# All taps of a depthwise convolution on VectorE for the second column group, with LayerNorm's reciprocal root by Ln and Exp

## What was changed

The diagonal matmuls of group 1 and their weights are gone, and all 31 taps of both groups are VectorE's. The first KH = 10 taps of the channel chunks 0 and 1 go to accumulators in the buffer of hidden activations (`head`), as the convolution's own accumulators share memory with the input of the `z` stage; taps are so issued between the `z` units. For new tokens, the sum over their history (the new positions hold zeros) is computed in the first down phase, and the four new positions are added by `sample_new` behind the `z` units. LN_AT moves group 1's LayerNorm two blocks later in the down phase, with the last tile's shift and output inside the output projection; the root and reciprocal become Ln and Exp with a scale of -0.5 on ScalarE.

```diff
-CV = (0, 2)
-
-LN_AT = (4, 2)
+KH = 10
+
+LN_AT = (4, 4)
...
-DSEQ_PE = (down_seq(0, 0) + cv_seq(0) + q_seq(0) + down_seq(0, 1) + cv_seq(1) + [("o", b, h) for b in BLOCKS[0] for h in range(2)]
+DSEQ_PE = (down_seq(0, 0) + q_seq(0) + down_seq(0, 1) + [("o", b, h) for b in BLOCKS[0] for h in range(2)]
            + q_seq(1) + down_seq(1, 0) + [("o", b, h) for b in BLOCKS[1] for h in range(2)] + down_seq(1, 1))
...
-        sprod = h32[:, o:o + NSS * DSEQ * CONV_W].rearrange("p (s i k) -> p s i k", i=DSEQ, k=CONV_W)
+        sprod = qbuf[:, :, :].rearrange("p g n -> p (g n)").bitcast(F32)[:, 0:NSS * DSEQ * CONV_W].rearrange("p (s i k) -> p s i k", i=DSEQ, k=CONV_W)
+        head = [h32[:, HMAX // 2 + c * NP[1]:HMAX // 2 + (c + 1) * NP[1]] for c in range(2)]
+        assert HMAX // 2 + 2 * NP[1] <= 8 * HMAX // 2
         o += 2 * HMAX
         ssums_t = [h32[:, o + i * NPS:o + (i + 1) * NPS] for i in range(2)]
         o += 2 * NPS
-        sacc = h32[:, o:o + 4 * ST].rearrange("p (c n) -> p c n", n=ST)
-        assert o + 4 * ST <= JC * HMAX // 2
+        assert o <= JC * HMAX // 2
+        sacc = usext[:, :, :, :].rearrange("p c s n -> p (c s n)").bitcast(F32).rearrange("p (c n) -> p c n", c=4)[:, :, 0:ST]
...
-        conv_order = [(G, c, k) for G in range(2) for p in (0, 2) for k in range(4 * CV[G], CONV_W) for c in (p, p + 1)]
+        conv_order = [(G, c, k) for G in range(2) for p in (0, 2) for k in range(0, CONV_W) for c in (p, p + 1)]
         v_cv = sig("v_cv", conv_order)
         v_hist = sig("v_hist", range(4))
         v_hp = sig("v_hp", range(2))
         v_sum = sig("v_sum", [(G, g, k) for G in range(2) for g in range(4) for k in (("p", "s") if G else ("p",))])
...
                     transpose(("d1", 15 + c))
-            conv(1)
             for i, b in enumerate(BLOCKS[0]):
...
             def ln_std(G, t):
                 N = TILES[G][t][1]
                 e.wait_ge(v_ln.s, v_ln.at((G, t, 0)))
-                e.activation(out=ln_rstd[:, 0:N], in_=ln_rstd[:, 0:N], func=AF.Sqrt).then_inc(a_std.s, 1)
+                e.activation(out=ln_rstd[:, 0:N], in_=ln_rstd[:, 0:N], func=AF.Ln).then_inc(a_ln.s, 1)
+                e.wait_ge(a_ln.s, a_ln.at((G, t)))
+                e.activation(out=ln_rstd[:, 0:N], in_=ln_rstd[:, 0:N], func=AF.Exp, scale=-0.5).then_inc(a_std.s, 1)
 
...
             def ln_second(i):
 
-                if i == 1:
+                if i == 3:
                     ln_copies(1, 0)
-                elif i == 2:
+                elif i == 4:
                     ln_mean(1, 0)
                     ln_copies(1, 1)
                     ln_std(1, 0)
-                elif i == 3:
+                elif i == 5:
                     ln_mean(1, 1)
                     ln_copies(1, 2)
                     ln_std(1, 1)
-                elif i == 4:
+                elif i == 6:
                     ln_out(1, 0)
-                elif i == 5:
                     ln_mean(1, 2)
+                elif i == 7:
                     ln_std(1, 2)
                     ln_out(1, 1)
-                elif i == 7:
-                    ln_out(1, 2)
 
...
                     store_y(BLOCKS[0][-1])
+                    ln_out(1, 2)
                 deviation(("out", b))
...
-                    e.scalar_tensor_tensor(out=usext[:, c, :, CH:CH + DSEQ], in0=seqs(th[:, Np:N]), scalar=1.0, in1=seqs(ah[:, Np:N]), op0=ALU.add, op1=ALU.mult)
...
                     G, c, k = pending["conv"].pop(0)
                     Np = NP[G]
-                    acc = c32[G][:, c, 0:Np]
-                    if (G, k) == (0, 0):
-
-                        e.wait_ge(pe_u.s, pe_u.at(z_units(0)[-1]))
-                        e.wait_ge(v_un.s, v_un.at(("z", 0, c, 1)))
+                    early = c < 2 and k < KH
+                    acc = head[c][:, 0:Np] if early else c32[G][:, c, 0:Np]
+                    was = head[c][:, 0:Np] if c < 2 and k <= KH else acc
+                    if (c < 2 and k == KH) or (c >= 2 and k == 0):
+                        e.wait_ge(pe_u.s, pe_u.at(z_units(G)[-1]))
+                    if k == 0:
+                        e.wait_ge(v_un.s, v_un.at(("z", G, c, len(TILES[G]) - 1)))
                         e.tensor_scalar(out=acc, in0=ubuf[:, c, 0:Np], scalar1=cc(C_WDW + c * CONV_W), scalar2=cc(C_BDW + c), op0=ALU.mult, op1=ALU.add).then_inc(v_cv.s, 1)
                         continue
-                    if k == 4 * CV[G]:
-
-                        e.wait_ge(a_cv.s, a_cv.at(("c", G, c, len(TILES[G]) - 1)))
-                    else:
-                        e.wait_ge(v_cv.s, v_cv.at((G, c, k - 1)))
-                    ins = e.scalar_tensor_tensor(out=acc, in0=ubuf[:, c, k:k + Np], scalar=cc(C_WDW + c * CONV_W + k), in1=acc, op0=ALU.mult, op1=ALU.add)
+                    e.wait_ge(v_cv.s, v_cv.at((G, c, k - 1)))
+                    ins = e.scalar_tensor_tensor(out=acc, in0=ubuf[:, c, k:k + Np], scalar=cc(C_WDW + c * CONV_W + k), in1=was, op0=ALU.mult, op1=ALU.add)
                     ins.then_inc(v_cv.s, 1)
 
...
-            def sample_conv(c):
+            def sample_history(c):
 
                 if c:
                     e.wait_ge(v_sc.s, v_sc.at((c - 1, 1)))
@@ -1021,10 +984,23 @@
                 e.tensor_tensor(out=sprod, in0=windows, in1=taps.unsqueeze(1).unsqueeze(1).broadcast_to([128, NSS, DSEQ, CONV_W]), op=ALU.mult).then_inc(v_sc.s, 1)
                 e.wait_ge(v_sc.s, v_sc.at((c, 0)))
                 e.tensor_reduce(out=seqs(sacc[:, c, :]), in_=sprod, op=ALU.add, axis=mybir.AxisListType.X).then_inc(v_sc.s, 1)
-
-            def sample_bias(c):
                 e.wait_ge(v_sc.s, v_sc.at((c, 1)))
-                e.tensor_scalar(out=c32[1][:, c, NP[1]:NG[1]], in0=sacc[:, c, :], scalar1=cc(C_BDW + c), scalar2=None, op0=ALU.add)
+                e.tensor_scalar(out=sacc[:, c, :], in0=sacc[:, c, :], scalar1=cc(C_BDW + c), scalar2=None, op0=ALU.add).then_inc(v_sc.s, 1)
+
+            def sample_new(m):
+
+                for c in range(4):
+                    w = cc(C_WDW + c * CONV_W + CONV_W - 1 - m)
+                    new, acc = seqs(usnew[:, c, :]), seqs(sacc[:, c, :])
+                    if m == 3:
+                        e.wait_ge(v_sc.s, v_sc.at((c, 2)))
+                        e.wait_ge(v_un.s, v_un.at(("z", 1, c, 2)))
+                    else:
+                        e.wait_ge(v_sn.s, v_sn.at((m + 1, c)))
+                    if m:
+                        e.scalar_tensor_tensor(out=acc[:, :, m:DSEQ], in0=new[:, :, 0:DSEQ - m], scalar=w, in1=acc[:, :, m:DSEQ], op0=ALU.mult, op1=ALU.add).then_inc(v_sn.s, 1)
+                    else:
+                        e.scalar_tensor_tensor(out=seqs(c32[1][:, c, NP[1]:NG[1]]), in0=new, scalar=w, in1=acc, op0=ALU.mult, op1=ALU.add)
 
...
-            def ln_inverse(G, t):
+            def ln_prod(G, t):
                 N = TILES[G][t][1]
                 e.wait_ge(a_std.s, a_std.at((G, t)))
-                e.reciprocal(out=ln_rstd[:, 0:N], in_=ln_rstd[:, 0:N]).then_inc(v_ln.s, 1)
-                e.wait_ge(v_ln.s, v_ln.at((G, t, 1)))
                 e.tensor_tensor(out=ln_mr[:, 0:N], in0=psg[t % 2][:, 0:N], in1=ln_rstd[:, 0:N], op=ALU.mult).then_inc(v_ln.s, 1)
 
...
             def beside_first(n):
 
-                if n < 8:
-                    conv(3 - n % 2)
+                if n < 6:
+                    conv(3 - n % 2 if n < 5 else len(pending["conv"]))
                 if n == 7:
-                    conv(len(pending["conv"]))
                     history()
...
             def beside_second(n):
 
-                if n < 4:
-                    conv(3 - n % 2 if n < 3 else len(pending["conv"]))
-                elif n == 6:
+                if n < 7:
+                    conv(3 - n % 2 if n < 6 else len(pending["conv"]))
+                elif n == 10:
                     ln_var(1, 0)
-                elif n == 7:
-                    ln_inverse(1, 0)
-                elif n == 8:
+                elif n == 11:
+                    ln_prod(1, 0)
                     ln_scale(1, 0)
-                elif n == 9:
+                elif n == 12:
+                    ln_shift(1, 0)
                     ln_var(1, 1)
-                    ln_shift(1, 0)
-                elif n == 10:
-                    ln_inverse(1, 1)
-                elif n == 11:
+                elif n == 13:
+                    ln_prod(1, 1)
                     ln_scale(1, 1)
-                elif n == 12:
+                elif n == 14:
+                    ln_shift(1, 1)
                     ln_var(1, 2)
-                    ln_shift(1, 1)
-                elif n == 13:
-                    ln_inverse(1, 2)
-                elif n == 14:
+                elif n == 15:
+                    ln_prod(1, 2)
                     ln_scale(1, 2)
-                elif n == 15:
-                    ln_shift(1, 2)
 
...
+                    if (f, G) == (0, 0) and n % 4 == 2:
+                        sample_history(n // 4)
...
+                    if G == 0 and i < 7:
```

(65 more changed lines are left out.)

24 lines of the change are left out of this document (4 added, 20 removed).

## The computation

```python
def layernorm(x, g, b):
    xf = x.astype(jnp.float32)
    mu = jnp.mean(xf, axis=-1, keepdims=True)
    xc = xf - mu
    var = jnp.mean(xc * xc, axis=-1, keepdims=True)
    y = xc * lax.rsqrt(var + EPS) * g.astype(jnp.float32) + b.astype(jnp.float32)
    return y.astype(x.dtype)
...
    x = x + 0.5 * swiglu(rmsnorm(x, g1), w1g, w1u, w1d)
    h = rmsnorm(x, gm)
    z = h @ w_in + b_in
    u = z[..., :C_CONV] * jax.nn.sigmoid(z[..., C_CONV:2 * C_CONV])
    p_in = z[..., 2 * C_CONV:]
    u_ext = jnp.concatenate([conv_prev.astype(u.dtype), u], axis=1)
    c = depthwise_causal_conv(u_ext, w_dw, b_dw)      # 31 taps, 512 channels
    c = jax.nn.silu(layernorm(c, ln_g, ln_b))
    p_ext = jnp.concatenate([pool_prev.astype(p_in.dtype), p_in], axis=1)
    q = multiscale_pool(p_ext, pos0, w_pool, pool_scale)
    x = x + jnp.concatenate([c, q], axis=-1) @ w_out + b_out
    x = x + 0.5 * swiglu(rmsnorm(x, g2), w2g, w2u, w2d)
```

## The kernel as it stood

| | before |
|---|---|
| median time | 1186.55 us (1185.37 to 1187.74, 2 runs) |
| the profiled execution's own time | 1185.69 us |
| its span, slowest core | 1184.1 us |
| TensorE busy | 1162.6 us, 98% |
| VectorE busy | 653.4 us, 55% |
| ScalarE busy | 396.5 us, 33% |
| chain that ended last | TensorE 94%, DMA 2%, ScalarE 2%, VectorE 1% |
| granted TensorE clock | 0.992 to 0.998 over the cores |

### Profiler output for the unedited kernel

The page is one execution under the profiler, slowest core; times in us unless marked ns, Lnnn a source line. Parts: engine busy times, 40 slices in busy tenths (PEclk is TensorE's granted clock), DMA queues, the critical chain, the costliest instruction groups (busy, mean ns, idle before and its releaser), DMA issues.

```text
span 1184.1 us, 18827 instructions; the slowest of 8 cores (1180.7 to 1184.1 us)
## 1 busy us (share of the span) xinstructions
PE 1162.6 (98%) x6428; PEld 614.3 (52%) x6428; DVE 653.4 (55%) x806; ACT 396.5 (33%) x680; POOL 98.2 (8%) x177
## 2 busy tenths in 40 slices
PE   6999999999999999999999999999999999999997
PEld 5444444445566666444665444444444666666443
DVE  3233212222499999967387888899567422222232
ACT  5368411224313211152745413211456411111111
POOL 0200000010111110001100111111000100000000
PEclk7999999999999999999999999999999999999999
DMA  7999943269755564224974999767248994444221
GB/s 201 175 214 199 227 84 86 104 131 197 132 105 102 107 107 72 89 101 111 198 130 170 222 143 145 122 103 121 106 111 268 233 170 73 71 69 70 84 83 59
DMA packets 44618, 156.78 MB, mean 132 GB/s; under 512 B 5776, under 2 KB 6928, under 8 KB 44496
## 3 DMA queue, kind: packets, MB, share of 16 engines
q0 software_dynamic: 24992, 90.16, 46.9%
q1 hardware_dynamic: 13200, 43.55, 11.9%
q10 hardware_dynamic: 6336, 21.87, 4.7%
HBM read 210.55 MB, written 36.37 MB: 209 GB/s over the span
## 4 chain that ended last, share of the span: by engine, by line
PE 94%; DMA 2%; ACT 2%; issue 1%; DVE 1%; ACTq 0%; SPq 0%; DVEq 0%; POOLq 0%
PE psg L497 30%; PE psu L502 30%; PE psd L535 26%; PE psd L579 4%; PE pst L591 2%; DMA sb_stg<-xp 1%; PE psd L556 1%; DMA sb_w<-wgu 1%; ACT sb_xa L811 0%; PE psd L599 0%; ACT sb_xn L735 0%; PE psg L610 0%; PE psu L611 0%; DVE sb_stg L973 0%; DVE sb_xb L1090 0%
## 5 line engine op out<-in xcount | busy, mean ns | idle before, releaser
L535 PE MATMUL psd<-sb_w,sb_h 128*128 128x512 bf16 (+1 forms) x1496 | 326.1, 379 | 0.0
L949 DVE TENSOR_TENSOR sb_h<-psu,sb_sg 128x368 bf16<-128x368 f32 (+1 forms) x220 | 131.8, 599 | 249.2 <-PE psu L502 236.8
L700 ACT ACTIVATE sb_sg<-psg 128x368 f32<-128x368 f32 (+1 forms) x220 | 115.6, 525 | 412.3 <-PE psg L497 400.0
L535 PEld LDWEIGHTS psd<-sb_w,sb_h 128*128 128x128 bf16 (+1 forms) x1496 | 147.5, 99 | 171.7
L497 PE MATMUL psg<-sb_xb,sb_w 128*128 128x368 bf16 x1200 | 211.5, 319 | 0.3 <-ACT sb_sg L709 0.3
L502 PE MATMUL psu<-sb_xb,sb_w 128*128 128x368 bf16 x1200 | 211.5, 319 | 0.2 <-DVE sb_h L949 0.2
L497 PE MATMUL psg<-sb_xa,sb_w 128*128 128x512 bf16 x800 | 190.1, 381 | 3.4 <-ACT sb_xa L764 2.7
L502 PE MATMUL psu<-sb_xa,sb_w 128*128 128x512 bf16 x800 | 189.0, 379 | 0.0
L735 ACT ACTIVATE sb_xn<-sb_stg 128x1024 bf16<-128x1024 f32 (+1 forms) x67 | 70.7, 1055 | 252.3 <-DVE sb_stg L973 242.4
L502 PEld LDWEIGHTS psu<-sb_xb,sb_w 128*128 128x128 bf16 x1200 | 117.3, 98 | 70.0 <-issue 0.7
L497 PEld LDWEIGHTS psg<-sb_xb,sb_w 128*128 128x128 bf16 x1200 | 117.1, 98 | 70.3 <-issue 0.7
(11 more groups left out here) (110 smaller groups left out, 575.5 us busy)
## 6 DMA issues: line engine op xcount, KB each, us to landing
sb_w<-wgu POOLq DMA_DIRECT2D x88, 512.0 KB, 17.1
sb_w<-wd POOLq DMA_DIRECT2D x44, 512.0 KB, 5.2
xr<-sb_stg ACTq DMA_DIRECT2D x32, 512.0 KB, 4.7
sb_stg<-xr SPq DMA_DIRECT2D x32, 512.0 KB, 5.7
sb_stg<-xp SPq DMA_DIRECT2D x30, 512.0 KB, 10.7
xr<-bout POOLq DMA_DIRECT2D x16, 512.0 KB, 8.5
sb_w<-win POOLq DMA_DIRECT2D x12, 512.0 KB, 17.0
yp<-sb_stg SPq DMA_DIRECT2D x8, 512.0 KB, 2.6
```

Of the source, the lines that this page charges most:

```text
L535: ins = e.matmul(psd[DNO[x] % 2][0:rows, :], lhsT=h[:, j, c0:c0 + rows], rhs=flat_w(n0, flat), start=(j == 0), stop=(j == JC - 1))
L700: e.activation(out=dst[:, 0:N], in_=psg[UNIT_NO[u] % 2][:, 0:N], func=AF.Silu).then_inc(a_g.s, 1)
L949: e.tensor_tensor(out=h[:, j, c0:c0 + N], in0=psu[UNIT_NO[u] % 2][:, 0:N], in1=sg_t[k][:, 0:N], op=ALU.mult).then_inc(v_un.s, 1)
```

## Expected

TensorE, busy 98% of the span, was taken as the bound. Removed matmuls (-14.3 us) plus waits of 4 and 9 us gave about -1; as waits may overlap, the likeliest was 1183 us, range 1173 to 1190.

## Timing with the edit

New time over old: 1.0063, so slower.

The changed kernel takes 1194.25 us (median of 11 runs) against 1187.65 us for the kernel before (10 runs beside them): a ratio of 1.0063, 95% interval 1.0052 to 1.0074, so about 7.5 us slower. The forecast was 1183 us, range 1173 to 1190.

What follows compares the result with a forecast made beforehand.

Steps and rivals of the forecast that it cites:

- its sum: Whole kernel: -14.3 us of removed matmuls, +4 and +9 us of waits, about -1 us in total.
- The removal is worth 14.3 us: Group 1's 96 tap matmuls on TensorE go and nothing there replaces them: 14.3 us, the most the change can give.
- The gate-up stage of 512 columns: Per four units, VectorE's nine taps and four products take some 14.4 us against TensorE's 15.1 us, so they fit.
- The strongest way to a slower kernel: VectorE also falls behind in the 44 gate-up units, by 0.4 us each: 17 us more, 1200 us.
- About 4 us of waiting for the first output residual: After the last gated input unit, TensorE has 21 us of work; VectorE has 19.4 us of taps, 4 us small work, then residual.
- About 9 us at LayerNorm's last tile: End of down projection: VectorE's queue waits on ScalarE; chain 8 to 9 us, 2 hidden, some 3 added.
- The likeliest time, 1183 us: Whole kernel: set below the sum of about -1 us, as waits might overlap work counted in series; range 1173 to 1190.
- Ln and Exp with their table loads: Rival in the experiments, LayerNorm on ScalarE: these are to blame; Sqrt and reciprocal would give 1188 us or less; no chance given.
- The other rival: Rival in the experiments: 32 more taps load VectorE everywhere; moving the last tile saves under 3 us, 1191 to 1195; no chance given.

## Review

### Why the prediction was wrong

The main cause: taking 14.3 us of tap matmuls off TensorE gave way to waits of TensorE at two stage edges, the start of group 0's output projection and the passage from group 0's second down projection into group 1's output projection. There VectorE and ScalarE do their work in a fixed order, and something long stands in front of what TensorE needs. Together with the lower clock behind each wait the edges cost more than 14.3 us: 5.0 and 9.8 us of idle time, and 4.7 us by which the same output matmuls took longer. With LayerNorm's steps only put in another order on the two engines, and the same work done, the kernel went from 1.0063 to 0.9975 of the time before, 10.4 us less; with the 14 taps that stood ahead of the first output residual left out, and their places left empty, it went to 1.0004, 7 us less. With both of these, and four more taps put off elsewhere, the kernel ran at 0.9895, 12.5 us under the one before.

The step of the prediction that failed is its sum. It set against the 14.3 us only the waiting at the two edges, 4 and 9 us, put at nothing the lower clock behind a wait and the cost of the change's new early work, and then took the likeliest time lower still, as waits might overlap. The runs showed 5.0 and 9.8 us of waiting, 5.2 us by which TensorE's busy time fell short of the 14.3 us (4.7 us of them in the output matmuls behind the waits), 2.4 us of waits at the starts, and waits at both edges that were no shorter than counted.

Point by point:

- *The removal is worth 14.3 us, and nothing more can be had.* Borne out as far as the runs go. With the waits away, and the 14 taps left out, 12.5 us (10.7 to 14.2) came back, and TensorE was busy for 1149.0 us, 13.6 us less than before. A kernel that does all the work and has both edges free was not run; the best that does all the work is 0.25% faster than before.
- *The gate-up stage of 512 columns holds the extra taps.* Right: TensorE was busy for 220 us of 220 us from 640 to 860 us before and after, with VectorE's busy time up from 180.3 to 192.9 us. The strongest way to a slower kernel that was named, VectorE falling behind there, did not happen.
- *About 4 us of waiting for the first output residual.* Right in place and nearly in size: one wait of 4.8 us behind 14 taps that took 17.1 us.
- *About 9 us at LayerNorm's last tile.* Right in place and nearly in size: TensorE's idle time from 860 to 960 us grew from 1.7 to 11.5 us, by 9.8 us. VectorE stood for 5.4 us at the tile's product until ScalarE had done a sum of squares (1.06 us), two table loads of 1.28 us and three functions; one step earlier it had stood for 5.5 us at the variance of the same tile. What the prediction did not see was that ScalarE's queue held a second wait behind this one: with the last tile's steps moved alone, only 4 us came back, since TensorE then waited 5.6 us for ScalarE's outputs of the tiles.
- *No term for TensorE's clock.* This is the largest term that was missing. Behind the wait of 4.8 us the granted clock was 0.66 for 10 us (620 to 630 us), a mean between full speed, 2.4 GHz, and half of it, 1.2 GHz; behind the wait of 6.8 us it was 0.51 from 900 to 905 us. Behind the first of these waits 16 output matmuls took 6.2 us in place of 3.4 us, behind the second 12 took 4.4 us in place of 2.6 us. In all, TensorE's busy time fell by 9.1 us instead of 14.3 us; 4.7 of these 5.2 us are in the output matmuls, the rest is not placed. That this hangs on the waits is shown by taking them away one at a time: with the 14 taps left out group 0's output matmuls were back at the busy time of before (16.4 us in each half), and with LayerNorm in the other order those of group 1 were (18.5 us in each half).
- *The start of the change's new early work was taken as free.* VectorE's early taps for group 0 cost TensorE a wait of 1.6 us, which was gone when four of them were put off. In the first down phase TensorE waits 1.0 us at a place where, by the timeline, the new tokens' history holds VectorE up; no run moved that work. With one of 0.3 us, which the kernel before has too, TensorE's waits between 200 and 600 us are 2.9 us, where they were 0.5 us. Neither was in the sum.
- *The likeliest time, 1183 us, was put more than 2 us under the sum, as waits might overlap.* The wrong way. The sum itself, a gain of about one microsecond from 1186.55 us, gave some 1185.3 us, and the measured waits were longer than the counted ones at both edges, not shorter.

The account of the two profiled runs: -14.3 (matmuls) + 5.0 (first output residual) + 9.8 (LayerNorm's end) + 2.4 (starts) + 5.2 (longer busy time, mostly the clock) = +8.1 us, against 7.5 us by the ratio of the times and 9.2 us between the two spans, which are of different cores.

Two rivals fell. Ln and Exp with their table loads were not the cause: with Sqrt and a reciprocal in the same new places the ratio was 1.0062, that of the changed kernel. That exchange takes a table load of 1.28 us and a function of 0.51 us off ScalarE and adds a reciprocal of 2.44 us on VectorE, and TensorE's longest wait was 7.0 us in place of 6.8 us. The Trainium skill, "ScalarE: Activation LUTs", section "Table sets: the hidden batching unit", says that Ln and Exp share a table set and need one load; the trace agrees, with one load of 1.28 us before Ln and none before Exp. The other rival, that 32 more taps slow everything, is refuted by the gate-up stage above and by the order of LayerNorm alone making the change a gain.

### What to carry to other kernels

Work that is moved off a saturated engine must be followed to the next stage edge: count what stands in each helper's queue ahead of the first step that the saturated engine waits for, on every helper, as the second queue's wait only shows when the first is gone. At an edge put the steps that free a buffer ahead of any step that waits for a third engine, even if that one is needed soon. And give each wait of TensorE of several microseconds a second term, for the time at the lower clock behind it: here 2.7 us behind one of 4.8 us, and 1.8 us behind the same wait in the kernel with LayerNorm in the other order.

### What the runs showed of the hardware

The granted clock fell around single waits of 3.9, 4.8 and 6.8 us in a kernel in which TensorE is busy for 97% of the span: 5 us rows of 0.50, 0.66 and 0.51 stand at their end or behind them. Behind waits of 1.1, 1.6 and 1.8 us the rows show 1.00. That a pause so short makes the next dozen matmuls take 1.7 to 1.8 times as long (12 in 4.4 us in place of 2.6, 16 in 6.2 us in place of 3.4) was not expected. The size varies: behind the same wait of 4.8 us the two rows from 620 to 630 us show 0.66 and 0.66 in the changed kernel, and 0.77 and 0.89 in the one with LayerNorm in the other order. The Trainium skill, "TensorE: Matmul & The Clock Gate", section "Part 1: The HAM clock gate", says that throttled is the default state and activity releases it; the trace agrees in that four of the same matmuls took 1.87 us right behind the wait of 4.8 us and 1.03 us some 6 us later.
